# Expert rows of V gathered by groups of eight tokens, and summed in four column groups

### What is the reference?

```python
def block_fn(xb):
    qry = (xb @ w_query).reshape(P, PEER_HEADS, 2, PEER_HALF)
    s = jnp.einsum('phcd,hckd->phck', qry, sub_keys)
    top_s, top_i = lax.top_k(s, PEER_TOPK)
    cand_s = (top_s[..., 0, :, None] + top_s[..., 1, None, :]).reshape(P, PEER_HEADS, 256)
    cand_i = (top_i[..., 0, :, None] * PEER_N_KEYS + top_i[..., 1, None, :]).reshape(P, PEER_HEADS, 256)
    best_s, pos = lax.top_k(cand_s, PEER_TOPK)
    idx = jnp.take_along_axis(cand_i, pos, axis=-1)
    gate = jax.nn.softmax(best_s, axis=-1)
    act = jax.nn.gelu(jnp.einsum('pd,phkd->phk', xb, u_tab[idx]), approximate=False)
    coef = gate * act
    return jnp.einsum('phk,phkd->pd', coef, v_tab[idx])
```

### What does the change do?

The V gathers of a unit are ordered otherwise: one gather takes, instead of one pick of 128 tokens, all 16 picks of 8 tokens. The expert numbers and the coefficients are brought into that order by one small matmul each (`pe_places`, `pe_coefs`): VectorE spreads a unit's 128x16 numbers over 8 columns each by the token's place in its group of eight, and a product with the matrix `grp` leaves them as 128 (pick and token in the group) x 16 (groups). From the coefficients VectorE makes one 128x512 weight tile per unit, sixteen blocks of 128x32, and TensorE multiplies block by block into 32 rows of the PSUM banks, at the column positions 0, 32, 64 and 96 in turn. The scaled identities are gone. V has eight slots instead of seven, released in fours; the scores use one PSUM bank instead of two.

```diff
+        "oct": i[:, None] % 8 == np.arange(8)[None, :], "grp": i[:, None] // 8 == np.arange(16)[None, :],
+        "spread": np.arange(32)[None, None, :] == 8 * np.arange(4)[None, :, None] + (i // 16)[:, None, None],
...
-    NU, NV, ND = 7, 7, 16
+    NU, NV = 7, 8
...
+        for u in range(2):
+            self.pe_places(e, u)
         for u in range(self.units):
+            if u + 2 < self.units:
+                self.pe_places(e, u + 2)
+            self.pe_coefs(e, u)
             self.pe_sum(e, u)
             for step in self.after(u):
                 self.pe_step(e, *step)
...
-            if c >= 2:
-                e.wait_ge(*S.at(("sc", c - 2)))
+            if c >= 1:
+                e.wait_ge(*S.at(("sc", c - 1)))
...
+    def pe_places(self, e, u):
+        e.wait_ge(*self.V.at(("eX", u)))
+        e.matmul(self.place("e", u), self.eX.rearrange("p a s -> p (a s)"), self.k.const("grp"), start=True,
+                 stop=True).then_inc(*self.P.up(("eT", u)))
+
+    def pe_coefs(self, e, u):
+        e.wait_ge(*self.V.at(("cX", u)))
+        e.matmul(self.place("c", u), self.cX.rearrange("p a s -> p (a s)"), self.k.const("grp"), start=True,
+                 stop=True).then_inc(*self.P.up(("cT", u)))
+
+    def group(self, s):
+
+        return s % 4 * 4 + s // 4
...
-        for s in range(16):
-            g = 16 * u + s
-            e.wait_ge(*S.at(("dg", u, s)))
-            e.wait_ge(*self.l_v[g % self.NV].at(g))
+        e.wait_ge(*V.at(("W", u)))
+        for s0 in range(0, 16, 4):
             for nh in range(2):
-                m = e.matmul(k.banks[4 + t % 2 * 2 + nh], self.diag[g % self.ND], self.vsl[g % self.NV][:, nh * 512:(nh + 1) * 512],
-                             start=u % 8 == 0 and s == 0, stop=u % 8 == 7 and s == 15)
-            m.then_inc(*P.up(("y", g)))
+                for j in range(4):
+                    g, q = 16 * u + s0 + j, self.group(s0 + j)
+                    if nh == 0:
+                        e.wait_ge(*self.l_v[g % self.NV].at(g))
+                    m = e.matmul(k.banks[4 + t % 2 * 2 + nh][32 * j:32 * j + 32, :], W[:, q * 32:q * 32 + 32],
+                                 self.vsl[g % self.NV][:, nh * 512:(nh + 1) * 512], start=u % 8 == 0 and s0 == 0,
+                                 stop=u % 8 == 7 and s0 == 12, tile_position=(0, 32 * j))
+            m.then_inc(*P.up(("y", u, s0 // 4)))
...
-            e.wait_ge(*V.at(("cf", u)))
-            for s in range(16):
-                g = 16 * u + s
-                if g >= self.ND:
-                    e.wait_ge(*P.at(("y", g - self.ND)))
-                e.activation(self.diag[g % self.ND], k.const("ident"), ACT.Copy, bias=0.0,
-                             scale=self.cf[u % 2][:, s:s + 1]).then_inc(*S.up(("dg", u, s)))
...
     def pool_v(self, e, u, s):
-        g = 16 * u + s
+        g, q = 16 * u + s, self.group(s)
         if g >= self.NV:
-            e.wait_ge(*self.P.at(("y", g - self.NV)))
+            old = g - self.NV
+            e.wait_ge(*self.P.at(("y", old // 16, old % 16 // 4)))
         e.indirect_dma_start(self.vsl[g % self.NV], None, self.tables()[1],
-                             bass.IndirectOffsetOnAxis(ap=self.eid[u % 6][:, s:s + 1], axis=0)).then_inc(*self.l_v[g % self.NV].up(g))
+                             bass.IndirectOffsetOnAxis(ap=self.eidV[u % 6][:, q:q + 1], axis=0)).then_inc(*self.l_v[g % self.NV].up(g))
...
                 if s == 2 and u:
                     self.dve_coef(e, u - 1)
+                if s == 4 and u:
+                    self.dve_weights(e, u - 1)
...
     def dve_coef(self, e, u):
...
+        e.tensor_tensor(self.cX, self.ge[u % 2].unsqueeze(1).to_broadcast([128, 8, 16]), self.gX[u % 4], MUL).then_inc(*self.V.up(("cX", u)))
+
+    def dve_weights(self, e, u):
+        e.wait_ge(*self.P.at(("cT", u)))
         if u >= 2:
+            e.wait_ge(*self.P.at(("y", u - 2, 3)))
+        e.tensor_tensor(self.W[u % 2].rearrange("p (j r c) -> p j r c", j=4, r=4),
+                        self.place("c", u).rearrange("p (j r) -> p j r", j=4).unsqueeze(3).to_broadcast([128, 4, 4, 32]),
+                        self.k.const("spread").rearrange("p (r c) -> p r c", r=4).unsqueeze(1).to_broadcast([128, 4, 4, 32]),
+                        MUL).then_inc(*self.V.up(("W", u)))
...
+        e.scalar_tensor_tensor(self.eidf, self.pick[:, 0, :], 128.0, self.pick[:, 1, :], MUL, ADD).then_inc(*V.up())
+        e.wait_ge(*V.now())
+        e.tensor_copy(eid, self.eidf).then_inc(*V.up(("eid", u)))
+        e.tensor_tensor(self.eX, self.eidf.unsqueeze(1).to_broadcast([128, 8, 16]),
+                        self.k.const("oct").unsqueeze(2).to_broadcast([128, 8, 16]), MUL).then_inc(*V.up(("eX", u)))
         e.wait_ge(*S.at(("exp", u)))
         e.reciprocal(sm, sm).then_inc(*V.up())
-        e.wait_ge(*V.now())
-        e.tensor_scalar(gate, lg, sm, None, MUL).then_inc(*V.up(("gate", u)))
+        yield
...
+        e.tensor_scalar(lg, lg, sm, None, MUL).then_inc(*V.up())
+        e.wait_ge(*V.now())
+        e.tensor_tensor(gate, lg.unsqueeze(1).to_broadcast([128, 8, 16]), self.k.const("oct").unsqueeze(2).to_broadcast([128, 8, 16]),
+                        MUL).then_inc(*V.up(("gate", u)))
+        e.wait_ge(*P.at(("eT", u)))
+        e.tensor_copy(self.eidV[u % 6], self.place("e", u)).then_inc(*V.up(("eidV", u)))
```

More of the change, by code:

```diff
@@ L29, in constants @@
     }
+    parts["spread"] = parts["spread"].reshape(128, 128)
     t = np.arange(256)
@@ L129, in __init__ @@
         self.gates_d = nc.dram_tensor("gates_d", [2, 2, 2, 1024], F32, kind="Internal").ap()
-        self.arena_n = 41500
+        self.arena_n = 41600
         self.arena = self.tensor("arena", self.arena_n)
@@ L1152, in __init__ @@
         self.grow = {v: k.al(1024) for v in self.vs}
-        self.s2 = k.al(512)
         self.junk = [k.al(512).bitcast(BF16) for _ in range(2)]
-        self.diag = [k.al(128) for _ in range(self.ND)]
+        self.W = [k.al(512) for _ in range(2)]
+        self.eX, self.cX = k.al3(1, 8, 16)[:, 0], k.al3(1, 8, 16)[:, 0]
         self.val, self.idx, self.idf = k.al(32), k.al(32).bitcast(U32), k.al2(2, 16)
         self.wrk, self.cand, self.eq = k.al(256), k.al2(16, 16), k.al3(2, 16, 16)
+        self.s2 = self.eq.rearrange("p c k a -> p (c k a)")
         self.pos, self.pp, self.pf, self.pick = k.al(16).bitcast(U32), k.al2(2, 16).bitcast(U32), k.al2(2, 16), k.al2(2, 16)
         self.best, self.lg, self.sm = k.al(16), [k.al(16) for _ in range(2)], [k.al(1) for _ in range(2)]
-        self.gate, self.eid = [k.al(16) for _ in range(6)], [k.al(16).bitcast(U32) for _ in range(6)]
-        self.a, self.ge, self.cf = ([k.al(16) for _ in range(2)] for _ in range(3))
+        self.gX = [k.al3(1, 8, 16)[:, 0] for _ in range(4)]
+        self.eidf = k.al(16)
+        self.eid, self.eidV = ([k.al(16).bitcast(U32) for _ in range(6)] for _ in range(2))
+        self.a, self.ge = ([k.al(16) for _ in range(2)] for _ in range(2))
         back = k.top
@@ L1237, in pe_step @@
                 e.wait_ge(*V.at(("sk", 2)))
-            if c >= 2:
-                e.wait_ge(*S.at(("sc", c - 2)))
+            if c >= 1:
+                e.wait_ge(*S.at(("sc", c - 1)))
             for t in range(nt):
-                m = e.matmul(k.banks[2 + c % 2][:, t * 128:(t + 1) * 128], self.qs[c % 2][:, t * 128:(t + 1) * 128],
+                m = e.matmul(k.banks[2][:, t * 128:(t + 1) * 128], self.qs[c % 2][:, t * 128:(t + 1) * 128],
                              self.skT[:, c, :], start=True, stop=True)
@@ L1253, in pe_step, with place @@
                     m.then_inc(*P.up(("h", n)))
+    def place(self, kind, u):
+        c = (u % 4) * 16 + (64 if kind == "c" else 0)
+        return self.k.banks[3][:, c:c + 16]
+    def pe_places(self, e, u):
[8 more added lines that the diff above has]
+        return s % 4 * 4 + s // 4
     def pe_sum(self, e, u):
         k, P, V, S = self.k, self.P, self.V, self.S
-        t = u // 8
+        t, W = u // 8, self.W[u % 2]
         if u % 8 == 0:
@@ L1289, in act @@
             if u >= 2:
-                e.wait_ge(*V.at(("cf", u - 2)))
+                e.wait_ge(*V.at(("cX", u - 2)))
             e.activation(self.ge[u % 2], self.a[u % 2], ACT.Gelu, bias=0.0, scale=1.0).then_inc(*S.up(("gelu", u)))
-            e.wait_ge(*V.at(("cf", u)))
-            for s in range(16):
-                g = 16 * u + s
-                if g >= self.ND:
-                    e.wait_ge(*P.at(("y", g - self.ND)))
-                e.activation(self.diag[g % self.ND], k.const("ident"), ACT.Copy, bias=0.0,
-                             scale=self.cf[u % 2][:, s:s + 1]).then_inc(*S.up(("dg", u, s)))
             for step in self.after(u):
@@ L1310, in act_step @@
             e.wait_ge(*P.at(("s", c)))
-            e.activation(self.sc[:, :, c, :], k.banks[2 + c % 2][:, 0:nt * 128].rearrange("p (t k) -> p t k", t=nt), ACT.Copy,
```

(33 more changed lines are left out.)

### What did one profiled run look like?

How to read it: one execution, slowest core, us unless ns; L and a number is a source line. 1 busy time by engine, 2 the same in 40 slices (tenths; PEclk the granted TensorE clock), 3 DMA queues, 4 the chain that set the end, 5 groups by cost and what they waited for, 6 DMA issues and landing times. The chain is left out here.

```text
span 5261.4 us, 43069 instructions
## 1 busy us (share of the span) xinstructions
PE 4198.8 (80%) x15008; PEld 2350.9 (45%) x15008; DVE 2631.0 (50%) x5504; ACT 967.8 (18%) x2235; POOL 2159.2 (41%) x2006
## 2 busy tenths in 40 slices
PE   8889999899986776677776677856766798887898
PEld 1348874498743322222222223623222256633484
DVE  0245562545524456666666643365666334819351
ACT  0133321243211121111111111212111111010100
POOL 0005430144303567777777770066777500007100
PEclk9899999999998989998888898988899978985899
DMA  8510002100025899999999992389999823330243
GB/s 278 168 56 1 1 9 78 51 1 1 25 72 180 300 349 374 357 366 373 362 363 366 370 360 77 112 318 334 376 355 370 297 80 97 128 122 0 82 152 120
DMA packets 373430, 1036.96 MB, mean 197 GB/s; under 512 B 31269, under 2 KB 109281, under 8 KB 373201
## 3 DMA queue, kind: packets, MB, share of 16 engines
q0 software_dynamic: 225136, 816.83, 41.8%
q1 hardware_dynamic: 148080, 217.36, 12.7%
HBM read 1033.00 MB, written 1.08 MB: 197 GB/s over the span
## 5 line engine op out<-in xcount | busy, mean ns | idle before, releaser
L1269 PE MATMUL psum<-arena 128*128 128x512 f32 x3072 | 1533.5, 645 | 712.0 <-ACT arena L1297 302.8
L1269 PEld LDWEIGHTS psum<-arena 128*128 128x128 f32 x3072 | 597.7, 205 | 1642.7 <-issue 1288.6
L1387 DVE SCALAR_TENSOR_TENSOR arena<-arena 128x1024 bf16<-128x1024 f32 x768 | 938.6, 1224 | 694.6 <-DMA arena<-in_peer_u,arena 619.7
L1352 POOL DMA_INDIRECT arena<-in_peer_v,arena x768 | 875.5, 1140 | 321.6 <-issue 174.5
L1345 POOL DMA_INDIRECT arena<-in_peer_u,arena x768 | 779.6, 1015 | 481.1 <-issue 199.9
L259 PE MATMUL psum<-ring,arena 128*128 128x512 f32 (+2 forms) x1408 | 601.7, 591 | 26.3 <-DVE arena L2251 9.1
L259 PEld LDWEIGHTS psum<-ring,arena 128*128 128x128 f32 x1408 | 273.3, 202 | 350.5 <-issue 327.8
L210 PE MATMUL psum<-consts,arena 128*128 128x128 f32 (+4 forms) x1642 | 256.2, 307 | 212.3 <-DVE arena L346 116.9
L210 PEld LDWEIGHTS psum<-consts,arena 128*128 128x128 f32 (+4 forms) x1642 | 212.2, 166 | 278.8 <-issue 134.3
L1039 POOL TENSOR_TENSOR arena<-arena 128x512 f32<-128x512 f32 x224 | 254.3, 1161 | 176.0 <-PE psum L920 129.7
L297 PE MATMUL psum<-arena,ring 128*128 128x256 f32 x1408 | 313.9, 385 | 7.8 <-DVE arena L2246 7.8
(11 more groups left out here) (360 smaller groups left out, 4183.3 us busy)
## 6 DMA issues: line engine op xcount, KB each, us to landing
ring<-in_ada_w SPq DMA_DIRECT2D x48, 1024.0 KB, 5.2
ring<-in_ffn_w_up SPq DMA_DIRECT2D x44, 1024.0 KB, 5.1
ring<-in_dn_w_in SPq DMA_DIRECT2D x24, 1024.0 KB, 5.3
ring<-in_ffn_w_down SPq DMA_DIRECT2D x20, 1024.0 KB, 5.0
ring<-in_peer_w_query SPq DMA_DIRECT2D x16, 1024.0 KB, 5.3
arena<-in_peer_u,arena POOLq DMA_INDIRECT x768
arena<-in_peer_v,arena POOLq DMA_INDIRECT x768
ring<-in_ev_w_in SPq DMA_DIRECT2D x10, 1024.0 KB, 5.1
```

The lines of the kernel that those rows point to most:

```text
L1269: m = e.matmul(k.banks[4 + t % 2 * 2 + nh], self.diag[g % self.ND], self.vsl[g % self.NV][:, nh * 512:(nh + 1) * 512], start=u % 8 == 0 an ...
L1352: e.indirect_dma_start(self.vsl[g % self.NV], None, self.tables()[1], bass.IndirectOffsetOnAxis(ap=self.eid[u % 6][:, s:s + 1], axis=0)).t ...
L1387: e.scalar_tensor_tensor(self.junk[g % 2], self.us[g % self.NU], 1.0, self.h[:, u // 8, :], MUL, MUL, accum_out=self.a[u % 2][:, s:s + 1]) ...
```

### How fast was the old version?

| | |
|---|---|
| median of three runs | 5268.66 us |
| profiled execution, its own time | 5263.36 us |
| its span | 5261.4 us |
| TensorE busy | 4198.8 us (80%) |
| VectorE busy | 2631.0 us (50%) |
| ScalarE busy | 967.8 us (18%) |
| GpSimd busy | 2159.2 us (41%) |
| gathers of U and V | 768 and 768 |
| moved by the gathers' queue | 816.83 MB |
| granted TensorE clock, mean | 0.893 |

### Did it help?

Slower: a run takes 1.0% more time than it did.

The changed kernel takes 5327.5 us, the median of seven runs (5315.18 to 5338.01), against 5272.84 us before in the same comparison (eight runs, 5264.4 to 5275.44): a ratio of 1.0103 with a 95% interval of 1.009 to 1.0116, about 55 us slower. The profiled execution took 5328.45 us, 65 us more than that of before. The forecast was 5243 us and faster.

The account below looks back on a forecast made before the run. The prediction took DMA, not TensorE, to bound the expert layers, with gains only at layer ends and starts: 5268.7 - 20 (tails) - 8 (starts) + 2 (coarser slot release, later weights) = 5243 us, range 5222 to 5276.

Parts of the forecast that it names:

- VectorE gets four more small products, about 2 us per unit, and has the room: Steady expert layers: VectorE's four added products, one over 128x512 (0.69 us), about 2 us per 45 us unit, fit without cost.
- DMA is the bound: Steady expert layers: DMA engines 0.97 to 0.99 busy, 1.42 us per 512 KB gather, so lighter TensorE work buys nothing.
- The four column groups work together: TensorE's sums: four column groups run at once, so sums cost little after the last dot.
- Each tail gets 10 us shorter: End of each of two layers: VectorE's 29.7 us wait for the last sum shrinks about 10 us, 20 us in all.
- 18 to 20 us: What remains of the wait after the last dot: weights 2 us, eight gathers still to land 11 us, some latency.
- The start of a layer gets 8 us back: Layer starts, 25 and about 11 us lost: query matmuls stay, shorter sums give back a quarter, 8 us.
- The strongest way to be slower: Column groups run one after another: no tail gain, later weights, gathers wait for fours; about 5285 us; slower given 0.13.

### Why was the prediction wrong?

**The main cause.** The change put a wait on VectorE that the forecast did not see. The step that failed is "VectorE gets four more small products, about 2 us per unit, and has the room": it counted VectorE's added work and put the wait for what TensorE hands back at nothing, so the sum had no term for the middle of a layer. VectorE chooses the experts of a unit two units ahead, between the dots, and at the end of each choice it now copies the reordered expert numbers from PSUM. TensorE makes them by a tiny matmul that is queued behind the whole sum of an older unit, and that sum waits for its last V tile. VectorE stood there for 160 us in 21 waits between 2000 and 3000 us; 8 of these waits went on for 4.3 to 7.1 us after TensorE's recorded end, for a reason that is not shown. Put alone into the kernel before, a wait for the same sum cost some 60 us (ratio 1.0113), as much as the change (1.0103), with the same 352 GB/s in the steady part. Moving only that copy behind the next unit's weights took the changed kernel from 1.0103 to 1.0050. For the 27 units 3 to 29 of layer 0, from the first V gather of unit 3 to that of unit 30 in one profile each, the kernel before took 1250.9 us, the changed one 1294.1 us, the changed one with the copy moved 1256.3 us, and the kernel before with the wait 1306.7 us: there the wait explains 38 of 43 us.

**"DMA is the bound", with GpSimd left out of the sum: wrong as to the bytes, and it hid the cause.** The forecast took a DMA share of 0.97 to 0.99 for a bound in bytes and 1.42 us a gather for a transfer time. Halving the bytes of every V gather did not shorten the kernel (ratio 1.0049), while GpSimd's gathers and gaps filled 2.89 of 2.91 us a pair. A pair of gathers holds GpSimd for 2.15 us and two gaps of 0.30 us, 2.75 of its 2.87 us, and the forecast never wrote that down, though rows for it were at hand. The share did not tell the rate either: in 5 us windows of the kernel before with a share of 0.95 or more, between 2000 and 2900 us, the rate was between 326 and 416 GB/s, and in windows of 20 us it reached 410. But GpSimd is not the only limit: with the dots halved its gathers and gaps took only 2.55 us a pair, V gathers waited for slots instead, and the rate stayed at 367 GB/s.

**"VectorE has the room": right for the added work in the steady part, as far as tested, and wrong for the wait.** VectorE is 0.64 busy over 2000 to 2900 us before the change. The added instructions alone cost 19 us (ratio 1.0037), but none of it in units 3 to 29 of layer 0 (1249.9 us against 1250.9). When it does its work matters more than how much it is: a gather that begins during a dot ends some 0.8 us after it, 2.0 us at worst instead of 0.94 us, and GpSimd has little slack for that. The Trainium skill, page "SBUF — State Buffer", section "Who interferes with whom", says that a VectorE instruction with two inputs in SBUF contends with a GpSimd instruction that reads SBUF, and that whoever issues first holds the shared ports for its whole instruction. The traces agree for gathers that begin second: 0.95 us with no dot in progress, 1.89 us with one just begun, and 0.94 us for the 9 gathers that met an instruction with one of its inputs in PSUM. They show no delay the other way: dots that begin during a gather still take 1.22 us. After a stall VectorE makes up its dots with short pauses, and the gathers then take 1.4 to 1.5 us. In the profiled execution GpSimd is busy 53 us longer, of 65 us that the kernel is slower; of the 0.11 us that a pair takes longer over 2000 to 2900 us, 0.08 us are in its gathers. That longer gathers are how the wait reaches the end is argued from these rows and was not tested apart from the late release of V slots that the wait brings too. The two do not go one to one in other runs: with dots of half the length the gathers took 155 us less and the kernel 57 us less, 13 us of it in the steady parts, and with the added instructions alone the gathers took 29 us more and the profiled execution 15 us.

**"The four column groups work together": right.** In the changed kernel 32 passes (recorded matmuls over 512 columns) took 7.01 us from 2503.96 us on, most of them at a granted clock of 0.50, the 1.2 GHz level, TensorE having been busy for 0.27 us of the 10 us from 2490 us on. Four of them start within 0.02 us, and the next four 0.85 us later: 0.22 us a pass, where before one took 0.43 us at 1.00. TensorE lost 429 us of busy time, and the middle of the layers did not get shorter for it.

**"Each tail gets 10 us shorter": right in kind, mis-sized.** The waits for the last sum fell from 29.2 and 29.7 us to 24.4 and 23.2 us, 11 us in all instead of 20. The term that was too small is "18 to 20 us" for the weights, eight gathers still to land and some latency. The traces show that not eight but twelve V gathers begin after the last dot, in both kernels. In the changed one the first of them begins some 3 us after it, once the sum of the unit before has ended, the last 20.0 and 19.0 us after it, and the last sum ends 8.1 and 8.0 us after that.

**"The start of a layer gets 8 us back": wrong.** The forecast gave the shorter sums a quarter of the 36 us that it saw lost at the starts. The first three units, from the first V gather to that of unit 3, took 169.6 us before and 173.5 us after in layer 0, and 156.6 and 161.6 us in layer 1. The query matmuls and the exponential behind them hold VectorE up as before, 68.8 us in three waits before and 69.9 after.

**The strongest way to be slower, as the forecast had it, was another one:** column groups that run one after the other. It didn't happen. The one that did, a wait of VectorE, was not among the rivals.

**What stays open.** With the copy moved the changed kernel is still 27 us slower than before; the additional instructions cost 19 us by themselves, in a form that may hold gathers up more, and the shorter tails give 11 us back, so some 19 us or more have no name. The largest part lies in layer 1, where units 3 to 14 took 569.8 us against 557.3 us before. Weights two dots later, slots freed in fours and eight V slots instead of seven were not tried alone. Nor do the parts add up: the wait costs some 60 us in the kernel before, where it is also longer (189 us against 160), and its removal gives back 28 us in the changed one. Nor is it known why the release came late in 8 of 21 waits.

### What carries over to other kernels?

When one engine's order is made to pass through another engine's queue, look at what stands ahead in that queue and on what it waits; a tiny matmul behind a sum that waits for DMA is as late as the DMA. A consumer that picks its result up one unit later removes the wait. Before calling a stage bound by DMA, add up what the engine that issues the gathers spends per gather, gaps and all. If that sum nearly fills the period, the bytes alone do not set it, and work that lengthens the gathers can cost time; but look for the next limit, here the V slots, before counting on what a shorter gather would save.

### What did the runs show of the hardware?

- An indirect gather of 128 rows takes GpSimd 0.94 us and a gap of 0.30 us, for rows of 4 KB and of 2 KB alike; it grew to 1.9 us when it began just after the start of a VectorE dot of 1.22 us over two SBUF operands. Begun inside a VectorE instruction with one input in PSUM it stayed at 0.94 us (9 gathers with 0.2 to 0.65 us of that instruction left).
- The DMA engines moved up to 416 GB/s in 5 us windows, and up to 410 in windows of 20 us, in the middle of a stage whose mean was 366 GB/s at a share of 0.97. Windows of 5 us with a share of 0.95 or more had anything from 326 to 416 GB/s.
- In 8 of 21 waits TensorE's signal reached VectorE 4.3 to 7.1 us after the recorded end of the matmul that gives it, and in the other 13 within 0.12 us; the cause is not known.
- TensorE's mean granted clock over 2000 to 2900 us fell from 0.89 to 0.67 when its work there fell from 637 to 434 us busy. In the changed kernel it stood at 0.50 over 2490 to 2500 us, after TensorE had stopped at 2486.4 us, having been at 0.94 over 2485 to 2490 us. The kernel before with the added wait kept 0.88 and ran at the same rate of gathers as the changed one.
